# A decoder layer on eight cores: keys gathered by residue with four column groups at dilation 16, and a recurrence that accumulates in PSUM over all tiles

### Which function is being tuned?

```python
h = rms_norm(x, norm1_g)
qa, ka, va, qh, fh, ih, gh = split(h @ w_in)
# attention: 8 heads of 64, three dilated branches, windows of 128 steps
for window, dilation in ((128, 1), (512, 4), (2048, 16)):
    # query t sees keys t, t-d, t-2d, ..., t-window; keys with equal t mod d form a sequence
    o, lse = dilated_branch(qa, ka, va, window, dilation, slopes)
ya = sum of the three outputs, weighted by softmax over their lse
# HGRN2: 4 heads of 128
f = lb + (1 - lb) * sigmoid(fh);  k = (1 - lb) * sigmoid(-fh)
S_t = diag(f_t) S_{t-1} + k_t i_t^T;  o_t = S_t^T silu(qh_t)
x = x + concat(ya, rms_norm(o) * silu(gh)) @ w_out
x = x + memory cross-attention(x) ;  x = x + relu(h @ w_ff1)**2 @ w_ff2
```

### Which lines change?

In `project_context`, the two banks of `suffix` become one, and nothing clears it between tiles. For tile j TensorE first adds `upto_r` (one minus `after_r`) times the previous tile's logarithms, which completes that tile's sums, and then `after_r` times its own. The bank then holds, for each token of tile j, the sum over all later tokens of all tiles. `key_dec` is the exponential of that, and `gain_ps` accumulates over all 14 tiles, and is copied to `keep_state` once. `total`, `later`, `later_exp` and the scaling on VectorE go. The exponential and the product come one step earlier, and ScalarE's logarithm of tile j waits for the suffix of tile j - 1, where it waited for that of tile j - 2. Now TensorE waits for the exponential of tile j - 1 before it adds tile j.

In `mix`, K is not held for all positions. It is gathered by residue from DRAM, one DMA for each residue and chunk, transposed, and kept contiguous: `k_t` has three places for residues, `k_t1` three tiles for dilation 1. There are 29 sets of rows to turn in place of 18. Four are turned ahead in place of 8, and 25 are items `turn`: 9 in dilation 4, and 16 in dilation 16, one before each unit. With no `back`, there are 73 items in place of 60. At dilation 16 each pair of heads has its own 32 partitions of the score tile and 32 stationary columns, and the sums have 32 columns of weights stationary and 128 columns of V moving; both heads' outputs come out for each query, and VectorE keeps the right one by the masks `even` in two instructions for each four units. At dilation 4 the second chunk is padded with zeros to 128 rows. GpSimd writes `q16` in two instructions for a unit in place of four.

```diff
 def rows_of(io, n):
+    kind, at, chunk = turned_rows()[n]
+    if kind == "K4":
+        return io["k_rows"][(TILES - NEAR) * P:].rearrange("(j d) c -> j d c", d=4)[chunk * P:P + chunk * HD, at]
+    return io["k_rows"].rearrange("(j d) c -> j d c", d=16)[:, at]
...
-    LAG = 5
+    LAG = 4
...
+        suffix = ps("suffix", [P, BANK])
...
-                s = at(i - 3, "i")
+                s = at(i - 2, "i")
...
-                    act.activation(key_dec[:, j % 2], suffix[:, j % 2], ACT.Exp).then_inc(decay_ready, 1)
-                    act.wait_ge(later_ready, j)
-                    act.activation(later_exp[:, j % 3], later[:, j % 2], ACT.Exp).then_inc(later_exped, 1)
+                    act.activation(key_dec[:, j % 2], suffix[:], ACT.Exp).then_inc(decay_ready, 1)
...
-                        act.wait_ge(suffix_full, max(j - 1, 0))
+                        act.wait_ge(suffix_full, j)
...
-                    dve.wait_ge(gain_full, j + 1)
-                    dve.wait_ge(later_exped, j + 1)
-                    for h in range(HH):
-                        x = dve.scalar_tensor_tensor(keep["state"][:, h], gain_ps[:, cols], later_exp[:, j % 3, h:h + 1],
-                                                     keep["state"][:, h], ALU.mult, ALU.add)
+                if i == last_i + 4:
+                    dve.tensor_copy(keep["state"][:].rearrange("p h c -> p (h c)"), gain_ps[:]).then_inc(state_kept, 1)
...
-                s = at(i - 4, "i")
+                s = at(i - 3, "i")
...
-                    pe.wait_ge(state_ready, j)
...
-                    pe.wait_ge(decay_ready, max(j - 1, 0))
-                    pe.wait_ge(later_ready, max(j - 1, 0))
-                            pe.matmul(total[j % 2][:, 2 * h:2 * h + 2], part[:, j % 2, cols], ones_r[:],
-                    pe.matmul(suffix[:, j % 2], after_r[:], log_hi[:, j % 2], start=True, stop=False)
-                    pe.matmul(suffix[:, j % 2], after_r[:], log_lo[:, j % 2], start=False, stop=True).then_inc(suffix_full, 1)
+                    pe.wait_ge(decay_ready, j)
+                    for part in (log_hi, log_lo) if j else ():
+                        pe.matmul(suffix[:], upto_r[:], part[:, (j - 1) % 2], start=False, stop=True, skip_group_check=True)
+                    for n, part in enumerate((log_hi, log_lo)):
+                        mm = pe.matmul(suffix[:], after_r[:], part[:, j % 2], start=(j == 0 and n == 0), stop=True,
...
+        if x.dilation == 4:
+            items.append(("unit", x))
+            if x.pair >= 2 and x.r < 3:
+                items.append(("turn", ahead.pop(("K4", x.r + 1, x.pair - 2))))
+            elif x.r == 3 and x.pair:
+                items.append(("turn", ahead.pop(("K1", x.pair - 1, 0))))
+        elif x.dilation == 16:
+            if x.r == 0:
+                items.append(("turn", ahead.pop(("K16", 0, 0))))
+            if x.r < 15:
+                items.append(("turn", ahead.pop(("K16", x.r + 1, 0))))
+            items.append(("unit", x))
...
             for r in range(3, 16):
+                if r + 14 < len(turns):
+                    load_rows(r + 14)
                 load_16(r)
...
-            sp.wait_ge(score_read, place["back", 1] + 1)
+            sp.wait_ge(sums16_read, 4)
...
+                        dve.tensor_copy(turned_into(n), turned_from(bank, n)).then_inc(score_read, 1)
+                        dve.wait_ge(score_read, s + 1)
+                        dve.engine_nop().then_inc(k_t_ready, 1)
...
+                        dve.tensor_scalar(o16_even[:], group[:, :, 0:HD], even[:, 0:1], None, ALU.mult).then_inc(even_kept, 1)
+                        dve.scalar_tensor_tensor(o16[:, x.r - 3:x.r + 1, 0:HD], group[:, :, HD:], even[:, 1:2], o16_even[:],
...
-                        mm = pe.matmul(out, q16[:, x.r % 4, pair], k_t[pair // 2][:, pair % 2, x.r::16], start=(pair == 0), stop=(pair == 3))
+                        mm = pe.matmul(out[pair * 32:(pair + 1) * 32], q16[:, x.r % 4, pair], k_t[:, (4 + x.r) % 3, pair, 0:P],
+                                       start=True, stop=True)
...
-                    mm = pe.matmul(out, q4[:, x.r, x.pair], k_t[x.pair // 2][:, x.pair % 2, near * P + x.r::4], start=True, stop=True)
+                    mm = pe.matmul(out, q4[:, x.r, x.pair], k_t[:, x.r % 3, x.pair], start=True, stop=True)
...
-                    for h in range(HEADS):
-                        mm = pe.matmul(bank[0:HD, x.r % 4 * P + h * 16:x.r % 4 * P + (h + 1) * 16],
-                                       v16[:, x.r % 3, h * HD:(h + 1) * HD], pt_sb[:, x.ring, 0, cols], start=True, stop=True)
+                    for pair in range(4):
+                        mm = pe.matmul(bank[rows, x.r % 4 * P:(x.r % 4 + 1) * P], pt_sb[:, x.ring, 0, rows],
+                                       v16[:, x.r % 3, pair * P:(pair + 1) * P], start=True, stop=True)
```

208 lines of the change are left out of this document (92 added, 116 removed).

### What did one profiled run look like?

One profiled execution on the slowest core, in us unless ns is written; L12 is line 12 of the kernel. 1 busy time (PEld: TensorE's weight loads), 2 busy tenths in 40 slices (PEclk: granted clock), 3 DMA queues, 4 the chain that ended last, 5 costly groups with the idle time before them and its releaser, 6 DMA issues. The chain is left out here.

```text
span 984.5 us, 12840 instructions; the slowest of 8 cores (959.3 to 984.5 us)
## 1 busy us (share of the span) xinstructions
PE 914.2 (93%) x4756; PEld 774.1 (79%) x4756; DVE 530.2 (54%) x982; ACT 448.6 (46%) x760; POOL 71.6 (7%) x121
## 2 busy tenths in 40 slices
PE   5896999999999999999979899996888989999998
PEld 4685888888788888888767799874667879989896
DVE  5646557547653775475646422327555755555463
ACT  4445356446544754374434332334346335444351
POOL 0000100011001100110023333101000000000000
PEclk9899999999999999999988975667889999999999
DMA  7864265454424453342376212125633244455651
GB/s 233 262 194 161 85 214 175 149 170 162 161 97 162 176 171 103 117 155 97 131 201 227 76 49 65 33 67 191 237 120 136 87 171 168 174 179 194 214 184 43
DMA packets 40156, 147.50 MB, mean 150 GB/s; under 512 B 9504, under 2 KB 9888, under 8 KB 28960
## 3 DMA queue, kind: packets, MB, share of 16 engines
q1 hardware_dynamic: 34048, 135.69, 41.4%
q10 hardware_dynamic: 6048, 11.01, 3.0%
HBM read 133.54 MB, written 13.14 MB: 149 GB/s over the span
## 5 line engine op out<-in xcount | busy, mean ns | idle before, releaser
L762 PE MATMUL ctx_acc<-ctx_w_hi,ctx_a_hi 128*128 128x512 f32 x592 | 235.7, 398 | 21.5 <-DVE ctx_w_lo L595 12.1
L762 PE MATMUL ctx_acc<-ctx_w_lo,ctx_a_hi 128*128 128x512 f32 x592 | 233.4, 394 | 0.0
L762 PE MATMUL ctx_acc<-ctx_w_hi,ctx_a_lo 128*128 128x512 f32 x592 | 233.1, 394 | 0.0
L577 DVE TENSOR_TENSOR ctx_w_lo<-raw,ctx_w_hi 128x2048 fp32r<-128x2048 f32 x44 | 100.8, 2291 | 104.9 <-ACT ctx_w_hi L430 104.9
L762 PEld LDWEIGHTS ctx_acc<-ctx_w_hi,ctx_a_hi 128*128 128x128 f32 x592 | 113.1, 191 | 46.0 <-issue 17.2
L762 PEld LDWEIGHTS ctx_acc<-ctx_w_hi,ctx_a_lo 128*128 128x128 f32 x592 | 113.0, 191 | 24.4
L762 PEld LDWEIGHTS ctx_acc<-ctx_w_lo,ctx_a_hi 128*128 128x128 f32 x592 | 113.1, 191 | 23.4
L1966 DVE TENSOR_TENSOR fin_w_lo<-raw,fin_w_hi 128x2048 fp32r<-128x2048 f32 x42 | 95.2, 2290 | 62.6 <-ACT fin_w_hi L1892 62.6
L1892 ACT ACTIVATE fin_w_hi<-raw 128x2048 fp32r<-128x2048 f32 x42 | 79.0, 1906 | 54.6 <-PE fin_total L2236 38.3
L430 ACT ACTIVATE ctx_w_hi<-raw 128x2048 fp32r<-128x2048 f32 x44 | 84.0, 1908 | 1.7 <-ACT keep_plain_out L518 0.9
L2215 PE MATMUL fin_acc<-fin_a_hi,fin_w_hi 128*128 128x256 f32 x256 | 73.3, 286 | 3.7 <-ACT fin_z L1946 2.3
(11 more groups left out here) (259 smaller groups left out, 1522.1 us busy)
## 6 DMA issues: line engine op xcount, KB each, us to landing
raw<-in_w_in SPq DMA_DIRECT2D x36, 1024.0 KB, 6.0
raw<-in_w_ff SPq DMA_DIRECT2D x32, 1024.0 KB, 5.0
ctx_x_t<-in_x_t SPq DMA_DIRECT2D x16, 512.0 KB, 7.3
keep_y<-in_x_rows SPq DMA_DIRECT2D x16, 512.0 KB, 9.2
raw<-in_w_mkv SPq DMA_DIRECT2D x8, 1024.0 KB, 4.9
mix_v<-v_rows SPq DMA_DIRECT2D x20, 256.0 KB, 2.8
k_rows<-ctx_normed_out ACTq DMA_DIRECT2D x16, 256.0 KB, 2.0
v_rows<-keep_plain_out ACTq DMA_DIRECT2D x16, 256.0 KB, 3.6
```

The costliest lines, as they stand in the source:

```text
L577: dve.tensor_tensor(w_lo[:, c % 2, half], raw[:, half], w_hi[:, c % 2, half].bitcast(F32), ALU.subtract).then_inc(w_ready[half], 1)
L762: mm = pe.matmul(out, left, right, start=(k == 0 and j == 0), stop=(k == KT - 1 and j == 2))
```

### How fast was the old version?

| | us |
|---|---|
| median of 3 runs | 986.82 |
| lowest and highest | 981.12, 1023.36 |
| the profiled execution, its own time | 986.29 |
| its span on the slowest core (core 6) | 984.5 |
| shortest span of a core (core 0) | 959.3 |

### Faster or slower?

The kernel now needs 3.5% less time.

The changed kernel takes 955.1 us (median of five executions) for 986.8 us before. The ratio is 0.965, 95% interval 0.958 to 0.971. The other four here took 946.5, 946.6, 955.1 and 955.8 us; the profiled one (span 944.8 and 1.8 around it) is among the shorter.

What follows compares the result with a forecast made beforehand. TensorE was taken to bound the kernel, busy 470 of the context's 489.5 us on core 6, and slowed by its clock in `mix`. Terms -11 - 1 - 7 + 10 - 21 = -30 us from 986.3 gave 956 us, range 936 to 984.

Steps and rivals of the forecast that it cites:

- the two waits (-5.5): Context: TensorE's waits for `keep_state` (4.5 us) and `later` (1.0 us) both go, -5.5 us.
- I give back 1 us: Context: new waits of TensorE for ScalarE's exponential cost 1 us, bounded by all 5.5.
- Its own sign of being wrong: Context: the prediction is wrong if ScalarE's exponential holds TensorE in each group.
- The forecast was +10: Dilation 16: 69 us for 59.2, from 16 pairs in 66 us and 3 us behind dilation 4's stores.
- 0.58 of the time at half the clock: Dilation 16: share at half clock, from the old clock of 0.71, used to price 16 pairs at 66 us.
- four groups side by side: Rival, dilation 16: column groups overlap, scores and sums 0.22 us each for 0.52, 9.6 us less, 946 us; chance 0.15.
- issue may bind first: Dilation 16, argument against overlapping groups: sums with 64 columns already cost 0.065 us for only 16 moving columns.
- all at full clock, 51 us: Dilation 16: the low bound of the stage's time, -8 us.
- -21 forecast: Dilation 1 with the tail: 31.5 us for 52.5, between -26 and -12.
- a mixture of 23 us and 37 us: Dilation 1: 16 units take 23 us at full clock, about 37 at half; 31.5 us taken.
- Slower: Rival, dilation 16 scores and sums: groups one after another at half clock, pair 6.7 us, +48, 1004 us; chance 0.08.
- half clock throughout dilation 16: Rival, dilation 16: pairs of 5.4 us make 86 us, +27; 982 us in all; chance 0.20.

Runs made afterwards that it cites:

- e1: The kernel before with the changed kernel's context and its own `mix` as it was: 984.7 us, ratio 0.9925 to the kernel before.
- e2: The kernel before with the changed kernel's `mix` and the rows it loads, context as it was: 958.4 us, ratio 0.9726 to the kernel before.
- e8: The changed kernel with the second chunk of dilation 4's sums in 64 rows again: 952.0 us, ratio 0.962 to the kernel before.
- e10: The changed kernel with a chunk of the recurrence every third step, not every second, putting ticks into dilation 1: 971.0 us, ratio 0.972 to the kernel before.
- e3: The changed kernel with dilation 1's scores on all 128 rows, the other head's queries at zero: 945.3 us, ratio 0.956 to the kernel before.
- e6: The changed kernel with two extra full identity products ahead of each unit's scores in dilation 1: 967.8 us, no ratio.

### Why was the prediction right in sum and wrong in its parts?

**Context: mechanism right, 3 us too much.** The eight matmuls and the two waits (-5.5) are gone as said. The term that was mis-sized is "I give back 1 us": the exponential holds TensorE for 4.7 us on core 6. -6.6 - 5.5 + 4.7 = -7.4, and the mean core shows -7.8, e1 -6.9. The prediction had named the place ("in steps where ScalarE and VectorE also split a panel the cover is thin") and priced it too low. Its own sign of being wrong, that the exponential holds TensorE in each group of the context, came true in three groups of four. The matmuls' -6.6 was not measured alone. Over all kernels, on cores with a context clock of 0.97 or more, the new context ends 6.9 us earlier (58 cores, for 16 with the old one in the kernel before and e2).

**Start: nothing.** +0.2 for -1.

**Dilation 4: right, with two readings that cancel.** -8.1 for -7. The sums went from 0.75 to 0.44 us a unit, where I priced 0.84 to 0.45, since 0.84 was read between loads. The scores, keys with a step of 4 before and without one now, went from 0.66 to 0.33 us a unit, where I priced 0.56 to 0.34. At full clock that is 5.0 and 5.3 us for 16 units, for 6.2 and 3.5. What the stage keeps of either is less: e8 shows 1 to 3 us for the rows, and the keys were not tried alone. The -8.1 itself is one execution against one; with e1 beside the one before, and the ten executions that have this dilation 4 beside each other, it is nearer -6.

**Dilation 16: wrong in sign, by 26 us.** The forecast was +10, the mean core has -16.4. Two steps failed. First, the clock. I carried over "0.58 of the time at half the clock" from the stage before, while its level depends on the work that the change replaces. It was 0.88 on core 6, a share of 2 x (1 - 0.88) = 0.24: by my own formula 16 / (0.76/3.2 + 0.24/5.2) = 56 us for 66. Second, the groups: 0.25 and 0.33 us where I had 0.52 twice. Against four groups side by side I had set that "issue may bind first", read from sixteen sums at 0.065 us each. It doesn't there: eight instructions in 0.25 us are 0.03 each. So a pair takes 2.67 us at full clock for 3.2 priced, and 4.0 at half the clock for 5.2: with these the formula gives 16 / (0.76/2.67 + 0.24/4.01) = 46 us, and the stage has 44.5. The waits were about as priced: 11 us allowed (0.5 for each pair and 3 behind the stores), 9.5 us idle, though the longest, 2.3 us, is for ScalarE and not for the stores. Even "all at full clock, 51 us", which I gave as the bound, was above all eight cores.

**Dilation 1 and the tail: wrong by 15 us.** -21 forecast, -5.8 on the mean core. That the ticks, the `back` items and the changes of place go was right, and the price of a unit at full clock was exact: 1.44 us. What failed is the clock again, the other way round. I took a mixture of 23 us and 37 us. There is no mixture: a core has 21.5 us or 36 to 38, the time that counts is that of the slowest core, and each of the six executions with these instructions had four or more cores at the lower one. Before the change, with ticks in the stage, there was a mixture: 0.59 to 0.85 on the eight cores. e10 puts ticks back and has 0.86 to 1.00, so their leaving the stage is the likely cause; e3 and e6 show that other full matmuls do the same. What about them holds the clock, their rows, their columns or the time that they fill, no run tells apart.

**The sum.** Against the forecast, dilation 16 took 26 us less on the mean core and dilation 4 one less; dilation 1 with the tail took 15 more, the context 3, `finish` 1.5 and the start 1 more. These leave 6 us: -36.3 for -30. On core 6, for which I priced, the same sum is -5.5 context, +0.6 start, -11.1 dilation 4, -14.7 dilation 16, -12.0 dilation 1 with the tail and +0.2 `finish`: -42.5. The median of the runs, 31.7 us below the one before, is closer to the forecast than either, and that is luck twice over: two large errors have opposite signs, 26 us too much for dilation 16 (10 of them the clock, most of the rest the groups) and 15 too little for dilation 1 (the clock), and the executions vary by 9 us. The rival of four groups side by side was right as a mechanism, 0.25 us for its 0.22. Its 946 us is met by the shorter executions and not by the median, and that too is no proof of its sum, since it took dilation 16 with the same wrong clock.

**Slower, and half clock throughout dilation 16:** neither happened. A pair took 2.67 us at full clock and 4.0 at half, below the 5.6 from which the slower case decides.

### What carries over to other kernels?

Price a stage's clock from what its new instructions do, not from the clock it had: here the same stage moved from 0.71 to 0.88 and the next from 0.67 to 0.54, and the same instructions took 21.5 or 37 us, by the core. Use 128 rows where it costs nothing, as with queries padded by zeros: here that took the changes of rows out (1.04 for 1.44 us a unit) and kept the clock up. Column groups gave 3.6 times on small independent products; look then at the clock of the stage behind them. Where one buffer takes the place of two, ask what stands in the reader's queue ahead of its read: here a split of 1.9 us cost 4.7 us of waits and 5 us at half the clock. And before a gain of a few us is given up as hidden in the spread, put the cores of several kernels together.

### What was unexpected of the hardware?

- Eight matmuls into four groups of 32 columns took 0.25 us (128 moving columns, f32), and eight of full width 0.90 us.
- The granted clock fell at the start of a stage whose scores have 64 rows, 2.7 us in, and stayed at 0.5 through 34 us of unbroken work; on other cores with the same instructions it never fell. With two full products more for each unit, seven cores of eight did more work in less time (27.6 us for 36.6). With full rows two cores lost the clock 1.8 us in and had it back after 3.4 us.
- The 64-row chunk in the sums of dilation 4 costs 0.29 us a unit, and scores with 64 rows among 128-row instructions cost 0.40 us. The rule that a change of mode drains TensorE (the Trainium skill, TensorEngine Tiling, Key Properties) agrees with both.
- Moving operands read with a step of 4 elements (f32, 192 columns) took 0.66 us for two instructions, and 0.33 without a step.
- One wait of 3.9 us in the context was followed by 5 us of matmuls at 0.43 us in place of 0.23.
